# Convolution in 8 phases, copied out four groups at a time, with the layer norm on channel rows

## The diff under test

The number of phases goes from 4 to 8: 32 groups of 16 channels, 5 matmuls of 128 columns each. Four groups fill one PSUM bank and leave it in one copy to STG in float32. 32 transfers bring the copies to channel rows (YC), and the layer norm's sums, its application and the SiLU run on those rows, in two halves of 512 positions; A_ is then written by ScalarE. The tap matrices are built two groups at a time. The sums stand behind later gate halves, and four other gate results (12 to 15 instead of 6 to 9) are parked. The diff, cut:

```diff
+NPH = 8
+NC = 128 // NPH
+NG = 32
+NQ = NG // 4
+NB = T // NPH
+NTAP = 5
+LN_BEHIND = {2: (0,), 3: (1,), 5: (2,), 8: (3,), 9: (4,), 10: (5,), 11: (6,), 12: (7,)}
...
         TensorE
-                def ln_sum(m):
-                    pe.wait_ge(dve_tiles, ("ysadd", p, m))
...
-                    mm = pe.matmul(PS[bank_of["lnsum", p]][:], ONESP, SQB[(2 * m + 1) % 4][:], m == 0, m == NG // 2 - 1)
...
-                def conv_group(g):
...
-                    for m in range(NTAP):
-                        mm = pe.matmul(out[:, 0:256], tw[:, m * 128:(m + 1) * 128], CV[g][:, 8 - m:264 - m], m == 0, m == NTAP - 1)
+                def ln_sum(n):
+                    h, c = divmod(n, 4)
+                    pe.wait_ge(act_tiles, ("ys", p, n))
+                    for key, sq in ((("lnmu", p, h), SQB[2 * (n % 2)]), (("lnsq", p, h), SQB[2 * (n % 2) + 1])):
...
+                        mm = pe.matmul(PS[bank_of[key]][:], ONES5[:], sq[:], c == 0, c == 3)
...
+                def conv_quad(q):
+                    out = opened_next(("cv", p, q), act_tiles)
+                    for e in range(4):
+                        g = 4 * q + e
+                        tw = TW[g // 2 % 6]
+                        pe.wait_ge(dve_tiles, ("tap", p, g // 2))
+                        pe.wait_ge(pool_tiles, ("halo", p))
+                        pe.wait_ge(cv_full[g], p)
+                        for m in range(NTAP):
+                            col = (g % 2 * NTAP + m) * 128
+                            mm = pe.matmul(out[:, e * NB:(e + 1) * NB], tw[:, col:col + 128], CV[g][:, NHALO - m:NHALO - m + NB], m == 0, m == NTAP - 1)
...
-                    for g in ((0,), (1, 2), (3, 4), (5,))[u]:
-                        conv_group(g)
-                    if u >= 2:
-                        ln_sum(u - 2)
-                for q in range(5):
-                    conv_group(6 + 2 * q)
-                    conv_group(7 + 2 * q)
-                    gate_half(q)
-                    ln_sum(q + 2)
-                gate_half(5)
-                ln_sum(7)
+                    if u >= 1:
+                        conv_quad(u - 1)
+                for q in range(3, NQ):
+                    conv_quad(q)
+                    gate_half(q - 3)
+                    for n in LN_BEHIND.get(q - 3, ()):
+                        ln_sum(n)
+                for n in range(5, 22):
                     gate_half(n)
+                    for m in LN_BEHIND.get(n, ()):
+                        ln_sum(m)
...
-                        for r in range(4):
-                            pe.wait_ge(ac_full[4 * kc + r], p)
+                        pe.wait_ge(act_tiles, ("silu", p, 1, kc))
...
         ScalarE
+                def conv_quad(q):
+                    act.wait_ge(pe_sums, ("cv", p, q))
+                    if q >= 4:
+                        for e in range(4):
+                            act.wait_ge(yc_full[4 * (q - 4) + e], p)
+                    act.activation(STG[q % 4], ps(("cv", p, q))[:], AF.Copy).then_inc(*act_tiles.up(("cv", p, q)))
+                def ln_tiles(n):
...
+                    act.activation(SQB[2 * (n % 2)][:], y, AF.Identity, bias=bias, scale=1.0)
+                    act.activation(SQB[2 * (n % 2) + 1][:], y, AF.Square, bias=bias, scale=1.0).then_inc(*act_tiles.up(("ys", p, n)))
...
         VectorE
                 for u in range(4):
...
+                    for step in range(u + 1):
+                        pool_step(u, step)
+                    pool_end(u)
+                    if u >= 1:
+                        tap_matrix(2 * u + 4)
+                        tap_matrix(2 * u + 5)
+                for g in range(12, 16):
+                    old_y(g - 12, g - 11)
+                    tap_matrix(g)
+                old_y(4, 8)
...
         SyncE
-                    for r in range(4):
-                        g = 4 * c + r
-                        sp.dma(CV[g][:, 8:264], GLU[c][32 * r:32 * r + 32, :]).then_inc(*cv_full[g].up(p))
+                    for r in range(8):
+                        g = 8 * c + r
+                        sp.dma(CV[g][:, NHALO:NHALO + NB], GLU[c][NC * r:NC * (r + 1), :]).then_inc(*cv_full[g].up(p))
...
+                for q in range(NQ):
...
+                    sp.wait_ge(act_tiles, ("cv", p, q))
+                    for e in range(4):
+                        r = 4 * (q % 2) + e
+                        sp.dma(YC[c][NC * r:NC * (r + 1), :], STG[q % 4][:, e * NB:(e + 1) * NB]).then_inc(*yc_full[4 * q + e].up(p))
```

More of the change, by code:

```diff
@@ L18 @@
 EPS = 1e-6
[L19 to L23, removed]
+NVL = 176
+NV = 368
+NPH = 8
[4 more added lines that the diff above has]
+NTAP = 5
+NHALO = NTAP - 1
+TWG = NTAP * NPH
 def block_table():
@@ L113, in prep_vecs @@
         v[:, b + 0:b + 8] = inp["mix_norm_g"][l].reshape(8, 128).T
[L114 to L120, removed]
+        v[:, b + 8:b + 12] = inp["conv_dw_b"][l].reshape(4, 128).T
+        v[:, b + 12:b + 16] = inp["conv_ln_g"][l].reshape(4, 128).T
+        v[:, b + 16:b + 20] = inp["conv_ln_b"][l].reshape(4, 128).T
+        v[:, b + 20:b + 28] = inp["pool_scale"][l].reshape(8, 128).T
+        v[:, b + 28:b + 36] = inp["xattn_norm_g"][l].reshape(8, 128).T
+        v[:, b + 36:b + 44] = inp["ffn_norm_g"][l].reshape(8, 128).T
+        v[:, b + 44:b + 176] = inp["ffn_dw_w"][l].reshape(3, 44, 128).transpose(2, 1, 0).reshape(128, 132)
     v[:, 2 * NVL:2 * NVL + 8] = inp["mem_norm_g"].reshape(8, 128).T
@@ L125, in prep_taps @@
 def prep_taps(inp):
-    out = np.zeros((2, NG, 32, 4, NTAP, 4), np.float32)
+    out = np.zeros((2, NG, NC, NPH, NTAP, NPH), np.float32)
     for l in range(2):
-        w = inp["conv_dw_w"][l].reshape(31, NG, 32)
-        for j in range(4):
+        w = inp["conv_dw_w"][l].reshape(31, NG, NC)
+        for j in range(NPH):
             for m in range(NTAP):
-                for jo in range(4):
-                    lag = 4 * m + jo - j
+                for jo in range(NPH):
+                    lag = NPH * m + jo - j
                     if 0 <= lag <= 30:
@@ L138, in prep_masks @@
     p = np.arange(128)
[L139 to L142, removed]
+    return np.ascontiguousarray((p[:, None] // NPH) == (p[None, :] // NPH)).astype(np.float32)
 class Signal:
@@ L289, in build_nc @@
         TAPt = sb("TAP", 2 * NG * TWG, BF16)
-        MASKt = sb("MASK", 256, BF16)
+        MASK = sb("MASK", 128, BF16)
+        ONES5 = sb("ONES5", 128, BF16)
         INVC = sb("INVC", 16, F32)
@@ L296, in build_nc @@
         RSB = sb("RS", T, F32)
-        CVH = sb("CVH", 2 * NG * 8, BF16)
+        CVH = sb("CVH", 2 * NG * NHALO, BF16)
         UPH = sb("UPH", 2 * 4 * 16, F32)
         FH = sb("FH", 2 * 44 * 2, BF16)
-        SPARE = sb("SPARE", 4096, BF16)
+        VO3 = sb("VO3", 2048, BF16)
         ARB = 44032
@@ L320, in build_nc @@
         GLU = [arena(c * 2048, T, BF16) for c in range(4)]
[L321 to L327, removed]
-        MG = [arena(16640 + i * 2048, T, BF16) for i in range(8)]
[L329 to L332, removed]
+        CV = [arena(8192 + g * 2 * (NB + NHALO), NB + NHALO, BF16) for g in range(NG)]
+        CVA = arena(8192, NG * (NB + NHALO), BF16)
+        STG = [arena(16640 + i * 2048, ST, F32) for i in range(4)]
+        YC = [arena((0, 4096, 24832, 28928)[c], T, F32) for c in range(4)]
+        A_ = [arena(8192 + c * 2048, T, BF16) for c in range(4)]
+        UP = [arena(24832 + i * 4160, 1040, F32) for i in range(2)]
+        MG = [arena(16640 + i * 2048, T, BF16) for i in range(8)]
+        ZP = [arena(33152 + c * 2048, T, BF16) for c in range(4)]
+        TW = [GBt[:, 4 * T + i * 256 * NTAP:4 * T + (i + 1) * 256 * NTAP] for i in range(3)]
+        TW += [arena(41344, 256 * NTAP, BF16)]
+        TW += [F[i][:, 0:128 * NTAP].bitcast(BF16) for i in range(2)]
+        GATE45 = TW[3]
         AQA = arena(0, 8192, BF16)
-        VOA = [arena(hd * 4096, 2048, BF16) for hd in range(3)] + [SPARE[:, 0:2048]]
-        EXS = [SPARE[:, 2048 + i * ST:2048 + (i + 1) * ST] for i in range(2)]
+        VOA = [arena(hd * 4096, 2048, BF16) for hd in range(3)] + [VO3[:, 0:2048]]
+        EXS = [F[2 * i][:, ST:ST + ST // 2].bitcast(BF16) for i in range(2)]
         PR = [arena(16384 + c * 2048, T, BF16) for c in range(8)]
@@ L360, in gate_tile @@
                 return SQB[k][:]
-            return half(TW[0], k - 4) if k < 6 else half(GB[(k - 6) // 2], (k - 6) % 2)
+            return half(GATE45, k - 4) if k < 6 else half(GB[(k - 6) // 2], (k - 6) % 2)
         def gate_at(n):
@@ L386, in build_nc @@
         cv_full = [signals.dma("cv_full%d" % g) for g in range(NG)]
-        ac_full = [signals.dma("ac_full%d" % g) for g in range(NG)]
+        yc_full = [signals.dma("yc_full%d" % g) for g in range(NG)]
         xt_full = [[signals.dma("xt_full%d_%d" % (s, c)) for c in range(8)] for s in range(2)]
@@ L594, in conv_group @@
-                def conv_group(g):
[L595 to L599, removed]
-                    for m in range(NTAP):
```

(233 more changed lines are left out.)

46 lines of the change are left out of this document (10 added, 36 removed).

## The computation

```python
h = rms_norm(x, mix_norm_g[l])
proj = h @ w_in[l]                                  # (B,S,3584)
a, gl, u_pool, g_conv, g_pool = jnp.split(proj, split_at, axis=-1)
# branch A, 512 channels
yc = a * jax.nn.sigmoid(gl)
yc = causal_dwconv(yc, conv_dw_w[l]) + conv_dw_b[l]     # 31 taps, one filter per channel
yc = jax.nn.silu(layer_norm(yc, conv_ln_g[l], conv_ln_b[l]))
yc = yc @ w_conv_out[l]                             # (B,S,1024)
# branch B
zp = multiscale_pool(u_pool)                        # trailing means over 2, 4, 8, 16
yp = jnp.einsum("bsgc,gcd->bsgd", zp, w_pool_grp[l]).reshape(b, s, d) * pool_scale[l]
x = x + (jax.nn.sigmoid(g_conv) * yc + jax.nn.sigmoid(g_pool) * yp) @ w_out[l]
```

## Where the time went without the edit

| | |
|---|---|
| time, median of 3 | 3763.32 us (3763.31 to 3763.75) |
| profiled execution, own time | 3762.83 us |
| its span, slowest core | 3761.3 us (cores 3756.8 to 3761.3) |
| granted TensorE clock | 0.998 to 0.999 |
| busy share | PE 98%, PEld 47%, DVE 68%, ACT 50%, POOL 11% |
| chain that ended last | PE 91%, DVE 3%, ACT 2%, issue 2%, DMA 1% |
| idle of PE before the 1152 convolution matmuls | 2.8 + 2.8 + 0.1 us |

### Profiler output for the unedited kernel

One profiled execution on the slowest core, in us unless ns is written; L12 is line 12 of the kernel. 1 busy time (PEld: TensorE's weight loads), 2 busy tenths in 40 slices (PEclk: granted clock), 3 DMA queues, 4 the chain that ended last, 5 costly groups with the idle time before them and its releaser, 6 DMA issues.

```text
span 3761.3 us, 54895 instructions; the slowest of 8 cores (3756.8 to 3761.3 us)
## 1 busy us (share of the span) xinstructions
PE 3688.6 (98%) x17693; PEld 1763.0 (47%) x18048; DVE 2574.0 (68%) x3336; ACT 1881.0 (50%) x3753; POOL 420.0 (11%) x577
## 2 busy tenths in 40 slices
PE   7999999999999999999999999999999999999998
PEld 3454444544444445444455444545445444454443
DVE  4558765587657976579675596655976579665777
ACT  4546434564554644555454564445645455454544
POOL 1210012100021000210002100021000210003000
PEclk9999999999999999999999999999999999999999
DMA  8683454834753346234576634637358334352342
GB/s 160 130 152 54 71 98 85 152 54 82 149 156 62 54 80 117 71 61 83 109 146 131 122 68 79 104 74 134 58 95 170 121 61 83 66 107 72 62 83 64
DMA packets 114276, 364.88 MB, mean 97 GB/s; under 512 B 12496, under 2 KB 47568, under 8 KB 89680
## 3 DMA queue, kind: packets, MB, share of 16 engines
q0 software_dynamic: 42624, 275.11, 42.1%
q1 hardware_dynamic: 71376, 86.24, 7.7%
HBM read 569.27 MB, written 33.55 MB: 160 GB/s over the span
## 4 chain that ended last, share of the span: by engine, by line
PE 91%; DVE 3%; ACT 2%; issue 2%; DMA 1%; SPq 0%; POOL 0%; DVEq 0%; ACTq 0%; POOLq 0%
PE ps L204 91%; DMA AR<-AR 1%; DVE X L210 1%; DVE H L220 1%; DVE F L210 1%; ACT AR L207 0%; ACT RS L207 0%; ACT SQ L207 0%; DMA AR<-xT 0%; DVE SQ L210 0%; ACT F L207 0%; DVE X L220 0%; DVE AR L210 0%; ACT L207 0%; DVE AR L220 0%
## 5 line engine op out<-in xcount | busy, mean ns | idle before, releaser
L204 PE MATMUL ps<-H,RING 128*128 128x512 bf16 x9526 | 2128.8, 379 | 26.3 <-DVE H L220 14.2
L204 PEld LDWEIGHTS ps<-H,RING 128*128 128x128 bf16 x9728 | 950.8, 98 | 1157.3 <-issue 37.3
L204 PE MATMUL ps<-AR,RING 128*128 128x512 bf16 (+1 forms) x4512 | 982.3, 373 | 5.4
L207 ACT ACTIVATE AR<-ps 128x512 bf16<-128x512 f32 (+2 forms) x1032 | 572.1, 585 | 581.1 <-PE ps L204 577.6
L220 DVE SCALAR_TENSOR_TENSOR F<-AR,VEC,F 128x1024 f32<-128x1024 bf16 (+1 forms) x552 | 682.5, 1236 | 101.8 <-ACT F L207 62.0
L204 PEld LDWEIGHTS ps<-AR,RING 128*128 128x128 bf16 x4608 | 450.8, 98 | 517.6
L207 ACT ACTIVATE SQ<-X 128x512 bf16<-128x512 f32 x384 | 240.9, 630 | 528.0 <-DVE X L210 527.4
L210 DVE TENSOR_TENSOR X<-ps,X 128x512 f32<-128x512 f32 x512 | 342.3, 686 | 234.2 <-PE ps L204 218.3
L229 POOL DMA_DIRECT2D RING<-wst x270 | 144.9, 540 | 2259.2 <-PE ps L204 2223.7
L207 ACT ACTIVATE GB<-F 128x1024 bf16<-128x1024 f32 (+1 forms) x216 | 205.2, 965 | 327.1 <-DVE F L220 327.0
L220 DVE SCALAR_TENSOR_TENSOR H<-X,VEC,RS 128x512 bf16<-128x512 f32 x320 | 229.3, 768 | 103.2 <-ACT RS L207 103.2
(11 more groups left out here) (88 smaller groups left out, 2171.3 us busy)
## 6 DMA issues: line engine op xcount, KB each, us to landing
RING<-wst POOLq DMA_DIRECT2D x166, 1024.0 KB, 12.4
RING<-wst POOLq DMA_DIRECT2D x64, 704.0 KB, 8.6
RING<-wst POOLq DMA_DIRECT2D x32, 768.0 KB, 11.5
AR<-AR SPq DMA_DIRECT2D x256, 64.0 KB, 2.2
X<-xT SPq DMA_DIRECT2D x64, 256.0 KB, 12.0
yT<-X SPq DMA_DIRECT2D x64, 256.0 KB, 4.8
AR<-xT SPq DMA_DIRECT2D x40, 256.0 KB, 12.0
WX<-wst POOLq DMA_DIRECT2D x8, 1280.0 KB, 20.1
```

The costliest lines, as they stand in the source:

```text
L204: return Counted() if self.h is None else self.h.matmul(out, lhsT=lhsT, rhs=rhs, start=start, stop=stop)
L207: return Counted() if self.h is None else self.h.activation(out=out, in_=in_, func=func, **kw)
```

## Measured

Change in run time: +3.5%.

The changed kernel is slower: the ratio to the kernel before is 1.0348, 95% interval 1.0328 to 1.0368, so about 3894 us against 3763. The profiled execution took 3892.1 us, its slowest core 3890.5 us, 129 us more than before. The forecast was 3738 us.

A forecast was written before the change was run, and what follows sets the result against it. TensorE was taken to bound the kernel where the change acts: 3763 - 40 (shorter stream) + 8 (loads) + 8 (late taps) - 4 (replaced waits) + 4 (SyncE's transfers) = 3739, say 3738 us; range 3712 to 3778 us.

The forecast's parts named there:

- A 128 column matmul takes 56 ns, the stream of TensorE is 40 us shorter: TensorE's stream: convolution matmuls fall from 126 to 72 us, 54 less; layer norm sums add 14; net 40 us shorter.
- the 8 us set aside for weight loads that aren't hidden: TensorE's 128 column matmuls: one load shows 98 ns, longer than 56 ns, so 8 us added for loads not wholly hidden.
- The tap matrices come about 1 us late in each pass, 8 us in all: Convolution's sixth quad: its tap matrices stand behind whole pooling chains, 8 us added; the replaced tap waits save about 4 us.
- SyncE's 64 issues may cost 1 to 2 us per pass, 4 us in all: SyncE's transfers, 0.78 us per issue: last rows come near 1062 to 1064, when the fourth sum is wanted; 4 us added.
- The tail has nine gate halves to hide some 13 us: From the last layer norm sum to the first branch: nine gate halves, 15.6 us, hide some 13 us.
- The strongest way to the other side, 3782 us: Convolution on TensorE: each matmul waits for its 98 ns load, staying at 125 us; about 3782 us; slower overall had 0.18.

## Looking back

### Why the prediction was wrong

The forecast was 3738 us and the kernel took 3892 us. The main cause of the loss: the change puts 32 transfers back to channel rows into the stretch in which three weight blocks of 1 MB are loaded, and makes the layer norm's sums in the middle of the convolution depend on them. Before, both batches of transfers lay clear of these blocks: in the third pass one was issued from 1012.2 to 1024.7 us, the blocks from 1031.6, and the other batch from 1069.3. After, the blocks take 91.5% of the 16 DMA engines for some 20 us, the transfers get 4.7%, and what else takes 2 us to land takes 15 to 20. ScalarE, whose copy of the fifth quad (four convolution groups in one bank) needs the staging tile of the first, stood 16.9 us in the third pass (148 us over the kernel), and TensorE waited 79 us for the sums. With the blocks cut to 128 of 4096 columns that wait was 9 us and the kernel took 3802.8 instead of 3892.1 us; with all bytes loaded at other times and the tap matrices ahead it took 3800.0, where the tap matrices alone gave nothing (3891.4).

Crowding is not all of the loss. With the loads moved away the kernel is still 37 us above the one before: its new waits are 57 us, 38.9 of them for the sums, the stream gives 40 back, and the rest, 37 - 57 + 40 = 20 us, is by difference the lower clock and smaller things.

Point by point:

- *A 128 column matmul takes 56 ns, the stream of TensorE is 40 us shorter.* Right. It takes 56 ns; the 8 us set aside for weight loads that aren't hidden were not needed. In the run with few waits (blocks cut, taps ahead, one transfer back of four) the third pass took 58.4 us from its first quad to its first branch, where the kernel before took 62.8 from the same point plus the 1.0 of its first group: 5.4 less, 43 us in 8 passes. The Trainium skill, TensorE: Matmul & The Clock Gate, section Back-to-back issue gap, gives 81 ns sustained for 128 columns and 131 ns for 512, and calls N/2.4 + 2.5 ns the gap of an isolated matmul. This trace differs from the sustained figures, with 56 and 216 ns in streams, and agrees with the formula.
- *The tap matrices come about 1 us late in each pass, 8 us in all.* Right mechanism, wrong size: they were 4.7 to 5.3 us late in seven passes and 2.3 in the first, 37 us. VectorE worked with hardly a pause up to them (13.04 of 14.23 us, then 6.23 of 6.65, in the third pass) and was that much further behind than the forecast had it. And the wait cost nothing by itself: with the taps ahead the time was the same, since the sums waited longer. With the blocks cut it was worth 20 us.
- *SyncE's 64 issues may cost 1 to 2 us per pass, 4 us in all.* This is the step that failed. It priced the issues, at 0.78 us each (they took 0.75 with the blocks cut and the taps ahead, 48.3 us for 64), and left out how long a transfer takes to land beside the weight blocks: 15 to 20 us. The kernel before could have warned of it: where its first batch met the end of another weight block, which held 89.3% of the DMA engines, transfers landed in 6.1 us, and in 2.2 us behind it. The step also looked only at the last row, wanted behind the ninth gate half, and not at the first quad, whose return the fifth copy waits for. The issues themselves mattered too, it seems: with cut blocks and taps ahead 34 us of waits for the sums were left, and with one of four transfers back 8.6 (3782.8 to 3748.4 us).
- *The clock was left out.* Before, TensorE had no gap in the convolution of over 1.4 us. After, it waits twice per pass, for 4.7 us and more (2.3 for the taps of the first pass), and the granted clock falls to half: 104 and 107 ns a matmul instead of 56 right behind the waits of the third pass. The span grew by 129 us. All waits of TensorE sum to 170.3 us against 41.6 before, 129 more; the stream gives 40 back, and the rest, 129 - 129 + 40 = 40 us, is by difference what the lower clock and smaller things took. The third pass bears this out: the two stretches behind its waits took 4.8 us longer than at 56 and 216 ns a matmul, which would be 38 us in eight like it, an estimate.
- *The tail has nine gate halves to hide some 13 us.* Right: no wait stands ahead of the first branch in six of the eight passes. In the two passes with the memory norm its squares, now behind gate half 19 instead of 13, came 4.1 us late each, which the forecast didn't have.
- *The strongest way to the other side, 3782 us,* was that each matmul waits for its weight load (its own terms add up to 3784). The 56 ns a matmul show that this did not happen; the loss came from elsewhere and was larger.

Left open is what part of the last 34 us is the number of issues and what part the bytes moved, and why the run with moved loads is 17 us above the one with cut loads; that its early block delays the transfers out (11.4 us of waits against 4.3) covers a part.

### What to carry to other kernels

In these traces a small transfer lands in 2 us when no weight block streams. Before moving one into another stretch, look at what the other queues carry there: beside a stream of large weight packets it took seven to ten times as long, and the engines that wait for it stood, with all that comes behind in their fixed order. On a kernel bound by TensorE a wait can cost more than its length: here some 40 us, by difference, came on top of 129 us of new waits, most of it from the clock that fell in them. And of two waits one after the other, removing the first gave nothing here (3891.4 against 3892.1 us) as long as the second ended on the same late transfer.

### What the runs showed of the hardware

- Matmuls of 128 x 128 weights by 128 columns, each with its own weight load, ran at 56 ns each in streams of 20, though one load shows 98 ns.
- Sharing of the DMA engines goes by packets, it seems, and not by bytes: from 1080 to 1100 us the weights' queue moved 3.15 MB in 426 packets (7.4 KB each) and SyncE's 0.15 MB in 630 (240 bytes each), 91.5% against 4.7% of the time, though transfers were waiting. The Trainium skill, DMA: Bandwidth & Descriptors, section Queues, rings and completion order, says that each engine goes round its queues a packet at a time. The packet counts are within a factor of 1.5 of each other, where the bytes differ by 21, which fits this roughly; no run tests it.
- A SyncE issue took 0.58 us in the median; during the blocks of the third pass single ones took 2.96 and 5.74 us. With the blocks cut the 64 issues of that pass took 46.5 us instead of 58.4. Part of the 58.4 is waiting for ScalarE's late copies, but the single long issues suggest that the crowded engines slow the issuing queue as well.
